# Two-layer diffusion backbone with a routed mixture of experts: order of work at the transitions

## The chip, the cores and the metric

The kernel runs on one core of a Trainium2 chip. The metric is the device time of one execution in microseconds (us). Three executions of the kernel before took 1502.72, 1504.95 and 1509.10 us; the median, 1504.95 us, is the time before.

A core has a matrix engine (TensorE, PE in the profile, with its weight loads as PEld), a vector engine (VectorE, DVE), an engine for functions of one operand (ScalarE, ACT), GpSimd (POOL), which here issues transfers, and SyncE (SP), which only issues transfers. The engines run their own instruction streams and meet at semaphores.

## The reference

Context tokens (256) and latent tokens (256), 1024 features each, go through two layers. In float32, cut to what matters:

```python
def layer(x, ctx, last):
    h  = modulate(rmsnorm(x, g1), sh1, sc1)          # adaLN: shift, scale, gate from silu(c) @ w_ada
    x  = x + ga1 * token_mixer(h, ...)               # attention and Fourier branch, gates, w_out
    h2 = modulate(rmsnorm(x, g2), sh2, sc2)
    aff = sigmoid(h2 @ w_router)                     # 16 experts, best group, top 2, weights to sum 1
    y = sum(gate[e] * ((silu(h2 @ w_gate[e]) * (h2 @ w_up[e])) @ w_down[e]) for e in range(16))
    x = x + ga2 * y
# the context tokens go the same way in layer 0; after layer 1: rmsnorm(x, g_final)
```

## The kernel before, in words

Activations lie feature by feature: `X` holds 8 tiles of 128 features by 512 tokens (`x_feat`; columns 0 to 255 context, 256 to 511 latent). A weight chunk is 128 x 1024 numbers (512 KB). SyncE loads it to `raw` (`w_raw`), ScalarE copies it rounded to `w_hi` (`split_hi`), VectorE subtracts to get `w_lo` (`split_lo`), and TensorE makes three products with them (`product`, lines 601 to 603). Chunks are numbered in the order of use; a chunk's buffer comes free, for SyncE's next load, once its `w_lo` is made (`lo_ready`). In the mixers the buffers hold 4 and later 8 chunks.

The order of each engine's work is written out by hand, once for each engine. Results in PSUM have seven banks in turn (`plan`, `take_tile`, `emptied`): the tile that is number n in the plan uses bank n mod 7 and waits until tile n - 7 has been emptied. Bank 7 stands apart.

Four places matter here.

**The start.** GpSimd loads the adaLN weights (`in_w_ada`) in blocks of four chunks; TensorE multiplies the first four blocks (16 chunks), ScalarE copies the sums out (`empty_ada`), TensorE turns them (`ada_turn`), VectorE makes shift and scale (`adaln`), and then, tile by tile, VectorE, ScalarE and VectorE make `xn`, `hf`, `h_hi` and `h_lo` (`norm`, `norm_apply`). The first product of step F waits for two tiles of `h_lo`. Meanwhile the first four chunks of `w_in` arrive and are split. When all eight tiles of `h_lo` are there, GpSimd writes 20 tiles of zeros (512 KB each) to `hsort`, `ybuf` and `yhalf` in device memory, and then loads adaLN block 5 and so on, one block at a time.

**The routing of layer 0** (`route`, `experts_tokens`). VectorE gives each token its rank within its expert. `picks(g)` compares ranks with slot numbers for four experts, `slot_ids` on TensorE multiplies that with the token numbers (line 1143), VectorE writes the `ids`, and GpSimd's `fetch(e)` gathers the rows of expert e from `hbuf`, where ScalarE's queue has put all tokens (`h_out`). TensorE turns the gathered rows of expert 0 (line 1166) and the expert loop begins.

**The transition between the layers** (`turn_results`, `side_sum`). The last expert of layer 0 isn't scattered and gathered: its result stays in `ytile` and is put in its tokens' places by a product with `place15` (`place_last`, line 902; the "held" expert). The other experts' rows are gathered by GpSimd into `y1` and `y2`, and VectorE weighs and adds them (`y_sum`). TensorE turns them onto the same bank (line 907), VectorE adds the bank to `X`, ScalarE squares it (`sq_latent`), TensorE sums the squares over the features (line 895), ScalarE takes the root, VectorE the reciprocal (`side_inverse`, line 1731), and tiles of `h_lo` follow for layer 1's step F. Between the eight additions to `X` and the reciprocal VectorE's stream has three `split_lo`.

**The end.** VectorE weighs the gathered rows of the two latent tiles (`gathered(0)`, `gathered(1)`, two instructions each on `y_last`), and takes the last expert's result out of PSUM (`result1(15)`, line 2169); TensorE adds that in the tokens' places (`put`, line 1281), and VectorE adds both (line 2272), before the last norm.

## Time and profile before

| | |
|---|---|
| median of three executions | 1504.95 us |
| the profiled execution's own time | 1510.52 us |
| its span, first to last instruction | 1508.6 us |
| PE busy | 1389.7 us, 92% |
| DVE, ACT, POOL busy | 798.7, 667.9, 170.6 us |
| chain that ended last: PE, DMA, DVE, ACT | 83%, 7%, 5%, 3% |
| granted TensorE clock, mean | 0.96 |

The span is a little shorter than the execution's time, by 1.9 us. TensorE is busy for 92% of the span, so what is left to take is its idle time, its work at the lower clock, and what it needn't do. The slices of the page show where these lie (each slice is 37.7 us; digits are tenths):

```profile
PE   4899999999998994999999996999998897999995
PEclk8899999999998996999999997999999898999998
DMA  9873564335872323699999984364341168999996
```

TensorE is less busy in slice 0 (the start), slice 15 (the routing of layer 0), slice 24 (the transition), and in the last one.

### The profile page before, as it was taken

How to read it: one execution, taken by the hardware profiler on the slowest of the kernel's cores; microseconds unless marked ns; L12 is line 12 of the kernel's file. 1: busy time of each engine (PE TensorE's matmuls, PEld its weight loads, DVE VectorE, ACT ScalarE, POOL GpSimd, SP SyncE). 2: the span in 40 equal slices, each digit the busy share in tenths (PEclk: the TensorE clock that was granted, in tenths of full speed). 3: DMA queues.
4: the chain of work that ended last, by engine and by line, in shares of the span. 5: the costliest groups of instructions: out<-in, count | busy, mean ns of one | idle time of the engine just before them, and what ended most of it. 6: DMA issues, size and time to landing. Idle time of an engine off the chain costs nothing.

```text
span 1508.6 us, 21616 instructions
## 1 busy us (share of the span) xinstructions
PE 1389.7 (92%) x8144; PEld 1055.6 (70%) x8144; DVE 798.7 (53%) x1317; ACT 667.9 (44%) x1105; POOL 170.6 (11%) x195
## 2 busy tenths in 40 slices
PE   4899999999998994999999996999998897999995
PEld 2677778885556873788888876998895695655651
DVE  1412354415774626899999976477328665111113
ACT  3532122334664315588888865563346633000001
POOL 5300110001320001041111111000000000000001
PEclk8899999999998996999999997999999898999998
DMA  9873564335872323699999984364341168999996
GB/s 361 312 304 126 196 237 154 97 98 187 256 228 85 97 99 134 211 397 382 397 380 373 365 325 161 98 184 151 99 126 57 57 224 306 415 415 415 415 415 257
DMA packets 117064, 361.92 MB, mean 240 GB/s; under 512 B 13938, under 2 KB 14259, under 8 KB 116338
## 3 DMA queue, kind: packets, MB, share of 16 engines
q1 hardware_dynamic: 91232, 272.81, 49.2%
q0 software_dynamic: 24992, 85.77, 15.8%
q10 hardware_dynamic: 754, 2.15, 0.4%
q8 instruction: 58, 0.95, 0.3%
q14 instruction: 28, 0.23, 0.0%
HBM read 341.38 MB, written 29.36 MB: 246 GB/s over the span
## 4 chain that ended last, share of the span: by engine, by line
PE 83%; DMA 7%; DVE 5%; ACT 3%; issue 1%; POOL 0%; ACTq 0%; SPq 0%; POOLq 0%; DVEq 0%
PE ps L601 18%; PE ps L603 18%; PE ps L602 18%; PE ps L1226 7%; PE ps L1248 3%; PE ps L877 3%; PE ps L1006 2%; PE ps L1029 2%; PE ps L1209 2%; DMA w_raw<-in_w_ada 2%; DMA ring<-in_w_e_down 1%; PE ps L1017 1%; DMA ring_h<-in_w_e_down 1%; PE ps L1166 1%; DMA w_raw<-in_w_in 1%
## 5 line engine op out<-in xcount | busy, mean ns | idle before, releaser
L597 DVE TENSOR_TENSOR w_lo<-w_raw,w_hi 128x1024 fp32r<-128x1024 f32 x224 | 270.6, 1223 | 322.9 <-ACT w_hi L593 321.4
L593 ACT ACTIVATE w_hi<-w_raw 128x1024 fp32r<-128x1024 f32 x224 | 235.7, 1058 | 333.1 <-PE ps L603 316.2
L601 PE MATMUL ps<-h_hi,w_hi 128*128 128x512 f32 (+1 forms) x704 | 249.6, 355 | 11.7 <-DVE h_lo L1768 6.4
L602 PE MATMUL ps<-h_lo,w_hi 128*128 128x512 f32 (+1 forms) x704 | 247.6, 352 | 0.0
L603 PE MATMUL ps<-h_hi,w_lo 128*128 128x512 f32 (+1 forms) x704 | 247.5, 352 | 0.0
L601 PEld LDWEIGHTS ps<-h_hi,w_hi 128*128 128x128 f32 x704 | 134.4, 191 | 34.1 <-DVE h_lo L1768 6.7
L603 PEld LDWEIGHTS ps<-h_hi,w_lo 128*128 128x128 f32 x704 | 134.3, 191 | 18.8
L602 PEld LDWEIGHTS ps<-h_lo,w_hi 128*128 128x128 f32 x704 | 134.4, 191 | 18.4
L597 DVE TENSOR_TENSOR w_lo_more<-w_raw,w_hi_more 128x1024 fp32r<-128x1024 f32 x96 | 114.6, 1222 | 4.0
L593 ACT ACTIVATE w_hi_more<-w_raw 128x1024 fp32r<-128x1024 f32 x96 | 101.0, 1060 | 22.8 <-PE ps L603 18.9
L564 POOL DMA_DIRECT2D w_raw<-in_w_ada x84 | 60.3, 727 | 338.0 <-PE ps L877 333.0
L1488 ACT ACTIVATE att_e<-ps,aneg 128x512 f32<-128x512 f32 (+1 forms) x96 | 58.2, 611 | 48.8 <-DVE aneg L1848 48.0
L1226 PE MATMUL ps<-ring,xT 128*64 128x256 f32 x560 | 65.3, 382 | 0.9 <-DMA ring<-in_w_e_up 0.9
L1226 PEld LDWEIGHTS ps<-ring,xT 128*64 128x64 f32 x560 | 40.2, 137 | 24.6 <-issue 6.1
L1847 DVE TENSOR_REDUCE amax<-ps 128x2 f32<-128x1024 f32 (+1 forms) x48 | 50.2, 1046 | 13.1 <-PE ps L1006 13.1
L601 PE MATMUL ps<-w_hi,xg_hi 128*128 128x512 f32 x128 | 52.7, 411 | 4.8 <-DVE xg_lo L2124 4.8
L1649 ACT ACTIVATE sg<-ps 128x256 f32<-128x256 f32 x16 | 6.1, 383 | 112.9 <-PE ps L1226 112.9
L1006 PE MATMUL ps<-qk 64*128 64x512 f32 (+1 forms) x192 | 49.0, 590 | 6.1 <-ACT att_e L1488 4.7
L1029 PEld LDWEIGHTS ps<-v_tok,att_at 128*128 128x128 f32 x320 | 39.5, 192 | 19.3 <-issue 13.3
L603 PE MATMUL ps<-w_hi,xg_lo 128*128 128x512 f32 x128 | 51.9, 406 | 0.0
L602 PE MATMUL ps<-w_lo,xg_hi 128*128 128x512 f32 x128 | 51.9, 406 | 0.0
L1029 PE MATMUL ps<-v_tok,att_at 128*128 128x128 f32 x320 | 48.4, 290 | 3.8 <-ACT att_at L1497 2.7
(325 smaller groups left out, 2558.5 us busy)
## 6 DMA issues: line engine op xcount, KB each, us to landing
w_raw<-in_w_ada POOLq DMA_DIRECT2D x84, 512.0 KB, 5.3
w_raw<-in_w_e_gate SPq DMA_DIRECT2D x64, 512.0 KB, 5.5
w_raw<-in_w_e_up SPq DMA_DIRECT2D x64, 512.0 KB, 7.7
w_raw<-in_w_e_down SPq DMA_DIRECT2D x64, 512.0 KB, 6.9
w_raw<-in_w_in SPq DMA_DIRECT2D x56, 512.0 KB, 3.8
ring<-in_w_e_up SPq DMA_DIRECT2D x40, 512.0 KB, 15.0
w_raw<-in_w_gate SPq DMA_DIRECT2D x32, 512.0 KB, 4.7
ring<-in_w_e_down SPq DMA_DIRECT2D x32, 512.0 KB, 15.3
```

The lines of the kernel that those rows point to most:

```text
L564: sp.dma_start(ada_slot(m), w_chunk(w_ada[layer], CK * ch, CW * g)).then_inc(ada_in[m if m < AF else m % AB], 16)
L593: act.activation(whi(n), raw[:, slot(n), :, :], ACT.Copy).then_inc(hi_ready, 1)
L597: dve.tensor_tensor(wlo(n), raw[:, slot(n), :, :], whi(n).bitcast(F32), ALU.subtract).then_inc(lo_ready, 1)
L601: pe.matmul(acc, sh, mh, start=first, stop=False, skip_group_check=True)
L602: pe.matmul(acc, sh, ml, start=False, stop=False, skip_group_check=True)
L603: return pe.matmul(acc, sl, mh, start=False, stop=last, skip_group_check=True)
L877: m = pe.matmul(ps[r0:r0 + AROWS, 7, 0:AC], at_g, ada_slot(m_)[:, k, half * AC:(half + 1) * AC], start=first, stop=last, skip_group_check= ...
L1006: m = pe.matmul(ps[:, 2 * (j % 2) + m_, 0:keys(q)], QK[d, h, q * P:(q + 1) * P], QK[d, HEADS + h, 0:keys(q)], start=True, stop=True)
L1029: m = pe.matmul(ps[:, 6, 0:P], AT[:, t % 2, k * P:(k + 1) * P], V[:, k, h * P:(h + 1) * P], start=k == 0, stop=k == nk - 1, skip_group_che ...
L1226: m = pe.matmul(ps[HC * half:HC * (half + 1), 0 if kind == "g" else 1, 0:DE // 2], xT1[:, (e // 2) % 2, kt, HC * (e % 2):HC * (e % 2 + 1)] ...
L1488: act.activation(E[:, b, m_, 0:keys(q)], ps[:, 2 * b + m_, 0:keys(q)], ACT.Exp, bias=aneg[:, b, m_:m_ + 1], scale=ATT_SCALE, accum_out=asu ...
L1847: link(dve.tensor_reduce(amax[:, b, :], ps[:, 2 * b:2 * b + 2, 0:keys(q)], AX.X, ALU.max))
```

## The change

At the start ScalarE copies the adaLN sums out ahead of the third and fourth `split_hi`, and makes the fourth inside the norm's loop; VectorE takes `rinv` out ahead of its splits and makes the third and fourth `split_lo` inside the loop. In the routing expert 0 is picked alone: its pick, its four products, its id and its fetch stand ahead of those of experts 1 to 3, which have a PSUM tile of their own. At the transition TensorE makes six of the held expert's products ahead of the wait for the gathered rows and the other two behind, and each sum of squares stands three turnings behind its tile. In layer 1 the same product and turning of the context rows stand in a function of their own, behind the wait. At the end `gathered(1)` stands ahead of `result1(15)`.

```diff
@@ the plan of PSUM tiles
             add_tile((i, "ids", 0), "dve")
+            add_tile((i, "ids", 1), "dve")
@@ GpSimd, routing
                 wait_emptied(pool, (i, "ids", 0))
-                for e in range(4):
+                fetch(0)
+                wait_emptied(pool, (i, "ids", 1))
+                for e in range(1, 4):
                     fetch(e)
@@ TensorE, transition
+        def turn_latents():
+            key = (1, "n1")
+            c0, c1, _ = side_cols["n1_1"]
+            for k in range(BANKS - 1):
+                take_tile(pe, ("yL", k))
+                last_expert("yL", k, 2, 4)
+            pe.wait_ge(y_sum, 2)
+            for k in range(KT + 3):
+                if k < KT:
+                    turn_rows("yL", k, 2, 4)
+                if 1 <= k < KT - BANKS + 2:
+                    take_tile(pe, ("yL", k + BANKS - 2))
+                    last_expert("yL", k + BANKS - 2, 2, 4)
+                if k == 3:
+                    take_tile(pe, key)
+                if k >= 3:
+                    pe.wait_ge(n_sq, KT * sq_order.index("n1_1") + k - 2)
+                    m = pe.matmul(bank(key)[:, c0:c1], ones, sqL[:, k - 3, :], start=k == 3, stop=k == KT + 2)
+                    m.then_inc(n_squ if k < KT + 2 else tile_done, 1)
...
-            if i:
-                side_sum("n1_1", (1, "n1"))
...
-            turn_results("yL", (2, 3))
+            turn_latents()
@@ TensorE, routing
             if i == 0:
-                key = (i, "ids", 0)
-                take_tile(pe, key)
-                slot_ids(0, bank(key)).then_inc(tile_done, 1)
+                for part, (e0, e1) in enumerate(((0, 1), (1, 4))):
+                    key = (i, "ids", part)
+                    take_tile(pe, key)
+                    pe.wait_ge(picked, part + 1)
+                    slot_ids(e0, e1, bank(key)).then_inc(tile_done, 1)
@@ ScalarE, norm_apply and start
                     act.activation(Hhi[:, k, :], hf[:, k % 2, :], ACT.Copy).then_inc(n_hi, 1)
+                    if k == 2:
+                        split_hi(act, 3)
...
-        for ch in range(4):
+        for ch in range(2):
             split_hi(act, ch)
         empty_ada(0)
+        split_hi(act, 2)
@@ VectorE, norm
+                if split and k in (1, 4):
+                    split_lo(dve, 2 if k == 1 else 3)
@@ VectorE, experts_tokens
             if i == 0:
-                slot_ids(0)
-                for ch in range(4):
+                picks(0, 1)
+                slot_ids(0, 0, 1)
+                picks(1, 4)
+                for ch in range(2):
+                    split_lo(dve, exp0[i] + ch)
+                slot_ids(1, 1, 4)
+                for ch in range(2, 4):
                     split_lo(dve, exp0[i] + ch)
                 return
@@ VectorE, start
-        for ch in range(4):
-            split_lo(dve, ch)
         wait_tile(dve, (0, "n1"))
         dve.tensor_copy(rinv[:, :], bank((0, "n1"))).then_inc(free_dve, 1)
         wait_emptied(dve, (0, "n1"))
+        for ch in range(2):
+            split_lo(dve, ch)
         adaln(0, 0, 0, 4, mod_a)
@@ VectorE, the end
                 gathered(0)
-                result1(NE - 1)
                 dve.wait_ge(y_in[3], 32 * DEPTH)
                 gathered(1)
+                result1(NE - 1)
```

Three places in the order of the instructions. VectorE at the start, before (x4 is four in a row; `rinv` is the norm's factor, `mod` and `sc` are adaLN's results, `xn` and `h_lo` the norm's tiles):

```order
L597 TENSOR_TENSOR w_lo<-w_raw,w_hi 128x1024 x4
L2059 COPY rinv<-ps 128x512
L1780 TENSOR_REDUCE mod_138<-ps 128x4x2 x4
L1785 TENSOR_TENSOR mod_138<-mod_138,vec_136 128x32
L1727 SCALAR_TENSOR_TENSOR sc_0_140<-mod_138,vec_136 128x16
L1765 TENSOR_TENSOR xn<-x_feat,rinv 128x512 x2
L1768 TENSOR_TENSOR h_lo<-hf,h_hi 128x512
```

VectorE at the start, now:

```order
L2092 COPY rinv<-ps 128x512
L598 TENSOR_TENSOR w_lo<-w_raw,w_hi 128x1024 x2
L1812 TENSOR_REDUCE mod_138<-ps 128x4x2 x4
L1817 TENSOR_TENSOR mod_138<-mod_138,vec_136 128x32
L1757 SCALAR_TENSOR_TENSOR sc_0_140<-mod_138,vec_136 128x16
L1795 TENSOR_TENSOR xn<-x_feat,rinv 128x512 x2
L598 TENSOR_TENSOR w_lo<-w_raw,w_hi 128x1024
L1800 TENSOR_TENSOR h_lo<-hf,h_hi 128x512
```

Two of the four splits have moved behind adaLN, one of them (the other is further down) between the second `xn` and the first `h_lo`.

VectorE in the routing of layer 0, before (`pick` holds the chosen slots, `ids` the token numbers, `xg_lo` the gathered rows' low part):

```order
L1973 TENSOR_TENSOR pick<-mrank,cst 128x4x512
L1979 TENSOR_SCALAR ids<-ps 128x4
L597 TENSOR_TENSOR w_lo<-w_raw,w_hi 128x1024 x4
L2124 TENSOR_TENSOR xg_lo<-ps,xg_hi 128x1024
L597 TENSOR_TENSOR w_lo_more<-w_raw,w_hi_more 128x1024 x2
```

And now:

```order
L2004 TENSOR_TENSOR pick<-mrank,cst 128x4x128
L2010 TENSOR_SCALAR ids<-ps 128x1
L2004 TENSOR_TENSOR pick<-mrank,cst 128x4x384
L598 TENSOR_TENSOR w_lo<-w_raw,w_hi 128x1024 x2
L2010 TENSOR_SCALAR ids<-ps 128x3
L598 TENSOR_TENSOR w_lo<-w_raw,w_hi 128x1024 x2
L2159 TENSOR_TENSOR xg_lo<-ps,xg_hi 128x1024
```

The pick of four experts has become one of one expert and one of three, and the id of expert 0 stands between them.

TensorE at the transition, before: the end of the turning, the sums and the first product of layer 1 (`y_130` is `y2`, the gathered rows; the first two rows stand eight times in turn):

```order
L902 MATMUL ps<-place_last,ytile 128x256
L907 MATMUL ps<-cst,y_130 128x128 x2
L895 MATMUL ps<-sq_latent,cst 128x256 x8
L601 MATMUL ps<-h_hi,w_hi 128x256
L602 MATMUL ps<-h_lo,w_hi 128x256
```

TensorE at the transition, now, from the first held product on:

```order
L902 MATMUL ps<-place_last,ytile 128x256 x6
L907 MATMUL ps<-cst,y_130 128x128 x4
L902 MATMUL ps<-place_last,ytile 128x256
L907 MATMUL ps<-cst,y_130 128x128 x2
L902 MATMUL ps<-place_last,ytile 128x256
L907 MATMUL ps<-cst,y_130 128x128 x2
L935 MATMUL ps<-sq_latent,cst 128x256
L907 MATMUL ps<-cst,y_130 128x128 x2
L935 MATMUL ps<-sq_latent,cst 128x256
```

Six held products stand together ahead of the turnings, and the sums of squares begin after the fourth turning instead of after the eighth; four of them end the sequence.

## Rows read from the trace of the kernel before

**Rows 1.** Timeline, 33 to 46 us; columns: start, us, engine, line, operation.

```profile
33.89 1.08 PE L877 MATMUL ps<-ada_more,cond 128*32 128x256 f32 x8 [0.93 <-DMA ada_more<-in_w_ada]
...
37.06 1.06 ACT L593 ACTIVATE w_hi<-w_raw 128x1024 fp32r<-128x1024 f32 x1 [1.03 <-DMA w_raw<-in_w_in]
...
38.53 0.66 PE L886 MATMUL ps<-cst,ada_row_h 128*128 128x128 f32 x2 [3.56 <-ACT ada_row_h L1444]
...
40.78 1.28 DVE L1765 TENSOR_TENSOR xn<-x_feat,rinv 128x512 f32<-128x512 f32 x2
...
45.74 0.79 PE L601 MATMUL ps<-h_hi,w_hi 128*128 128x512 f32 x1 [6.38 <-DVE h_lo L1768]
```

**Rows 2.** Windows: length, engines' busy time, PEclk, DMA share, GB/s.

```profile
45.00:50.00 5.00, 4.26 (x12) 3.40 (x13) 3.93 (x7) 4.90 (x10) 0.00 (x0) 0.60 1.03 387
50.00:55.00 5.00, 5.00 (x23) 4.00 (x22) 3.33 (x6) 4.90 (x11) 0.00 (x0) 1.00 0.12 43
915.00:920.00 5.00, 5.00 (x21) 4.50 (x21) 1.38 (x3) 1.25 (x3) 0.00 (x0) 0.56 0.28 113
```

**Rows 3.** Timelines: GpSimd from 54 us, TensorE to 100 us.

```profile
56.20 4.25 POOL L734 DMA_DIRECT2D hsort<-zrow  x8 [18.01 <-DVE h_lo L1768]
...
98.84 0.64 PE L877 MATMUL ps<-w_raw,cond 128*32 128x256 f32 x8 [1.35 <-DMA w_raw<-in_w_ada]
```

**Rows 4.** Timeline of the routing of layer 0, 583 to 602 us.

```profile
584.02 0.33 ACTq L1612 DMA_DIRECT2D hbuf<-h_tok  x1
584.23 2.29 DVE L1973 TENSOR_TENSOR pick<-mrank,cst 128x2048 fp32r<-128x2048 f32 x1
...
586.67 3.54 PE L1143 MATMUL ps<-tokr,pick 128*128 128x2 f32 x16 [3.72 <-DVE pick L1973]
590.25 0.16 DVE L1979 TENSOR_SCALAR ids<-ps 128x4 uint32<-128x4 f32 x1 [3.73 <-PE ps L1143]
...
591.33 1.17 POOL L760 DMA_INDIRECT xg<-hbuf,ids  x1 [131.96 <-DVE ids L1979]
...
597.09 1.96 PE L1166 MATMUL ps<-cst,xg 128*128 128x128 f32 x8 [6.88 <-DMA xg<-hbuf,ids]
```

**Rows 5.** Transfers: issues of 575 to 605 us, then tile ids.

```profile
hbuf<-h_tok ACTq DMA_DIRECT2D x4, 512.0 KB, 3.0
...
DMA to landing us min/median/max: 4.3/8.6/11.1
```

**Rows 6.** Timeline of GpSimd, 640 to 700 us.

```profile
655.88 4.84 POOL L760 DMA_INDIRECT xg<-hbuf,ids  x1 [0.30 <-issue]
```

**Rows 7.** Timeline between the two layers, 905 to 932 us.

```profile
913.25 1.22 PE L907 MATMUL ps<-cst,y 128*128 128x128 f32 x4 [6.49 <-DVE y L1727]
...
922.89 3.62 PE L895 MATMUL ps<-sq_latent,cst 128*128 128x256 f32 x16
...
923.50 3.49 DVE L597 TENSOR_TENSOR w_lo<-w_raw,w_hi 128x1024 fp32r<-128x1024 f32 x3
...
926.55 0.47 ACT L1430 ACTIVATE std<-ps,epst 128x256 f32<-128x256 f32 x1 [2.52 <-PE ps L895]
927.06 1.75 DVE L1731 RECIPROCAL rinv<-std 128x256 f32<-128x256 f32 x1
```

**Rows 8.** GpSimd's last issue, then tile y_last's transfers.

```profile
1482.81 0.94 POOL L809 DMA_INDIRECT y_last<-yhalf,loc  x1 [0.30 <-issue]
...
DMA to landing us min/median/max: 7.2/9.3/10.8
```

**Rows 9.** Timeline of the last stretch, 1495 to 1509 us.

```profile
1496.66 0.69 DVE L2169 TENSOR_TENSOR ytile<-ps,ga_half 128x512 f32<-128x512 f32 x1 [4.73 <-PE ps L1248]
1497.27 1.28 DVE L1727 SCALAR_TENSOR_TENSOR y_last<-y_last,gates,token_major 128x1024 f32<-128x1024 f32 x1
...
1497.41 1.99 PE L1281 MATMUL ps<-ytile,put_back 64*128 64x512 f32 x8 [0.80 <-DVE ytile L2169]
...
1499.90 2.36 DVE L2272 TENSOR_TENSOR y_last<-ps,y_last 128x1024 f32<-128x1024 f32 x2
```

More of the change, by code:

```diff
@@ L894, in side_sum, with last_expert @@
                 pe.wait_ge(n_sq, KT * sq_order.index(name) + k + 1)
-                m = pe.matmul(bank(key)[:, c0:c1], ones, (sqL if name == "n1_1" else sq1)[:, k, :], start=k == 0, stop=k == KT - 1)
+                m = pe.matmul(bank(key)[:, c0:c1], ones, sq1[:, k, :], start=k == 0, stop=k == KT - 1)
                 m.then_inc(n_squ if k < KT - 1 else tile_done, 1)
-        def turn_results(side, ts):
-            for k in range(KT):
-                take_tile(pe, (side, k))
-                pe.matmul(bank((side, k))[:, ts[0] * P:(ts[-1] + 1) * P], ytile[:, 1, k * P:(k + 1) * P],
-                          place15[:, ts[0] * P:(ts[-1] + 1) * P], start=True, stop=False, skip_group_check=True)
-                if k == 0:
-                    pe.wait_ge(y_sum, 2 if side == "yL" else 4)
-                for t in ts:
-                    m = pe.matmul(bank((side, k))[:, t * P:(t + 1) * P], y2[:, t, k * P:(k + 1) * P], ident,
-                                  start=False, stop=True, skip_group_check=True)
-                m.then_inc(tile_done, 1)
+        def last_expert(side, k, t0, t1):
+            pe.matmul(bank((side, k))[:, t0 * P:t1 * P], ytile[:, 1, k * P:(k + 1) * P], place15[:, t0 * P:t1 * P],
+                      start=True, stop=False, skip_group_check=True)
@@ new lines, in turn_rows, with turn_context @@
+        def turn_rows(side, k, t0, t1):
+            for t in range(t0, t1):
+                m = pe.matmul(bank((side, k))[:, t * P:(t + 1) * P], y2[:, t, k * P:(k + 1) * P], ident,
+                              start=False, stop=True, skip_group_check=True)
+            m.then_inc(tile_done, 1)
+        def turn_context():
+            pe.wait_ge(y_sum, 4)
+            for k in range(KT):
+                take_tile(pe, ("yC", k))
+                last_expert("yC", k, 0, 2)
+                turn_rows("yC", k, 0, 2)
@@ L1137, in _, with slot_ids @@
             m.then_inc(tile_done, 1)
-            def slot_ids(g, acc):
-                pe.wait_ge(picked, g + 1)
-                for e in range(4):
+            def slot_ids(e0, e1, acc):
+                for e in range(e0, e1):
                     for t in tl:
-                        m = pe.matmul(acc[:, 2 * e:2 * e + 2], pick[:, t, 4 * g + e, :], tokr[:, t, :],
+                        m = pe.matmul(acc[:, 2 * (e % 4):2 * (e % 4) + 2], pick[:, t, e, :], tokr[:, t, :],
                                       start=t == tl[0], stop=t == tl[-1], skip_group_check=True)
@@ L1308, in _ @@
                 turn_hidden(NE - 1)
-                pe.wait_ge(picked, 5)
+                pe.wait_ge(picked, 6)
                 for t in range(4):
@@ L1968, in experts_tokens, with picks, slot_ids @@
             chosen = pick if i == 0 else pick1
-            iota = spread(cs(C_IOTA, cap).unsqueeze(1).unsqueeze(1), [P, nt, 4, cap])
-            def picks(g):
-                ex = slice(4 * g, 4 * g + 4)
-                dve.tensor_tensor(chosen[:, t0:, ex, :], spread(mrank[:, t0:, ex].unsqueeze(3), [P, nt, 4, cap]), iota,
+            def picks(e0, e1):
+                iota = spread(cs(C_IOTA, cap).unsqueeze(1).unsqueeze(1), [P, nt, e1 - e0, cap])
+                dve.tensor_tensor(chosen[:, t0:, e0:e1, :], spread(mrank[:, t0:, e0:e1].unsqueeze(3), [P, nt, e1 - e0, cap]), iota,
                                   ALU.is_equal).then_inc(picked, 1)
-            def slot_ids(g):
-                key = (i, "ids", g)
+            def slot_ids(part, e0, e1):
+                key = (i, "ids", part)
                 wait_tile(dve, key)
-                dve.tensor_scalar(ids[:, 0:4], bank(key)[:, 0:8:2], float(FAR), None, ALU.add).then_inc(free_dve, 1)
-            picks(0)
+                dve.tensor_scalar(ids[:, e0:e1], bank(key)[:, 2 * e0:2 * e1:2], float(FAR), None, ALU.add).then_inc(free_dve, 1)
             if i == 0:
-                slot_ids(0)
-                for ch in range(4):
+                picks(0, 1)
[5 more added lines that the diff above has]
+                for ch in range(2, 4):
                     split_lo(dve, exp0[i] + ch)
                 return
-            for g in range(1, 4):
-                picks(g)
+            for g in range(4):
+                picks(4 * g, 4 * g + 4)
         def later_picks(g):
```

9 lines of the change are left out of this document (5 added, 4 removed).

## The prediction, as it stood before the result

> **What bounds the kernel now.** I read the share of busy time first: TensorE works for 92% of the span, and the chain of waits runs through it for 83%. So the order of the other engines counts only where TensorE stands still. The slices show four such places, and they are the ones the change touches; for each I read the timeline and asked which wait ends last.
>
> At the start TensorE's last adaLN product of the first sixteen begins at 33.89 us and ends at 34.97, but its turning of the sums begins only at 38.53, released by ScalarE's copy; VectorE reaches the first `xn` at 40.78 and the first product of step F begins at 45.74 after 6.38 us of idleness [rows 1]. The reader is to see that nothing but order held ScalarE back: the copy stood behind the last of four splits, 37.06 to 38.1, whose chunk arrived late.
>
> In the routing the first pick (2.29 us), TensorE's sixteen products (3.54 us), the ids, GpSimd's issue at 591.33 and the transfer follow one another, and TensorE waits 6.88 us, until 597.09, for the gathered rows [rows 4]. Between the layers TensorE waits until 913.25 for the weighed rows (6.49 us), turns, sums from 922.89, and VectorE's reciprocal begins at 927.06 [rows 7]. At the end VectorE has two instructions of 1.28 us for `gathered(1)` between the last expert's result and the final addition at 1499.90 [rows 9].
>
> Elsewhere I read no change: in the expert loop of layer 0 TensorE is fed without a gap, and the weights of layer 1's experts are released by that layer's own merge. A microsecond won ahead of these stages moves them as they stand.
>
> **The start.** Now the copy stands behind two splits and can begin when the sixteenth product ends, 34.97. The turning then begins at about 35.5 (before, 0.5 after the copy's start) instead of 38.53 [rows 1]. VectorE no longer has `rinv` between the turning and adaLN, which took 0.7 us of the path, so the first `xn` comes at 36.9, 3.85 us earlier than 40.78, and the first F product at 41.9. The split put between the second `xn` and the first `h_lo` (a third of 3.49 us [rows 7], 1.2) is hidden by ScalarE's three instructions on the first tile, during which VectorE has nothing; without that cover it would cost 1.2. The second tile of `h_lo`, on which F's first product waits, comes before ScalarE's fourth split. That split (1.0 us, as at 37.06) makes the later tiles later, but F's first chunk is 24 products, of which 12 run in 4.3 us and the next ones at 23 in 5 us [rows 2], nearly 7 us in all, and TensorE does not see it.
>
> GpSimd sees it. Its writes of zeros begin at 56.20, once the eighth tile of `h_lo` is there [rows 3]; they will begin 3.85 - 0.95 = 2.9 us earlier. Up to then the transfer engines have next to nothing to do (share 0.12 in 50 to 55 us [rows 2]); after it they are full, and the last chunk of adaLN block 5, which queues behind the zeros, lets TensorE go on at 98.84, after 1.35 us of idleness [rows 3]. So this stall ends 2.9 us earlier, not 3.85: what is late next is the transfer. I take 2.9. The bounds are 2.0 (the fourth gate chunk, whose load is now issued some 6 us later, delays the queue by most of its own transfer) and 3.9 (the queue drains earlier with the products).
>
> **The routing.** The pick of one expert is a quarter of 2.29, 0.6 to 0.7 us with its overhead, so it ends at 584.9. Four of the sixteen products of 3.54 us are 0.9 with the start, so the id is written by 586.25 instead of 590.4 [rows 4]. GpSimd issued 0.9 after the id; alone that would give 587.2, 4.2 earlier. But GpSimd first waits for all tokens in `hbuf`: their last write is issued at 584.02 [rows 4] and lands 3.0 later [rows 5], at 587.0, and with the same 0.9 the fetch begins at 588.0, 3.3 earlier. So the write of the tokens is late next. From the issue to TensorE's start it was 5.8 us, beside SyncE's first expert loads; the fastest gather landed after 4.3 [rows 5]. These loads are released by the splits, and the first split now ends 1.1 us after the issue, where it ended about 0.2 after it, so I take 0.3 off: 3.6. Bounds: 2.4 (an hbuf write that lands a microsecond later) and 5.4 (4.2 plus 1.2 for the fastest landing). The new work is hidden: the pick of three (1.75) and two splits (2.3) end at 590.3, the twelve products end at 590.8, the second ids at 591.0, the other two splits at 593.3, all before the rows arrive (593.5) and before VectorE's `xg_lo` (596.8). The new wait for the second ids has behind it on VectorE only those two splits; on GpSimd, fetches 1 to 3, still a little earlier than before.
>
> On GpSimd's issue one rule can be weighed. Its issue took 1.17 us at 591.33 [rows 4], but 4.84 at 655.88 [rows 6], both beside VectorE's splits. I take 1.17, the nearest row; the dear end is a rival below. The Trainium skill, SBUF — State Buffer, section "Who interferes with whom", says that a `tensor_tensor` with both inputs in SBUF can hold up GpSimd's reads only, and infers that descriptors, which are written, go on. By that rule pick and splits leave the issue at its short time and the sum as it is; the row with 4.84 does not bear the rule out as the whole story, so the rival keeps its chance.
>
> **The transition.** The held products are eight units of 0.85 us at the low clock or 0.44 at the full one (a sum, sixteen passes for eight in 3.62, is 0.45 [rows 7]). Six of them go to a stretch in which TensorE is idle anyway. Between the first turning's end and the last sum seventeen units are left of twenty-two. The granted clock was at its lower level, 1.2 GHz, until 919.4 (0.56 in 915 to 920 [rows 2]). If it is so again, the first turning ends at 914.3, six units at 0.85 take us to 919.4, seven more at 0.44 to 922.45, where the eighth turning ends: only 0.44 us earlier than 922.89. The sums would be done 2.2 us earlier, but the sums are not what is late next. VectorE adds the eighth tile, makes three splits from 923.50 on (3.49 us) and starts the reciprocal at 927.06, at the moment when ScalarE's root is ready (926.55 + 0.47) [rows 7]. The two were tied; the splits stay. The gain is therefore that of the eighth turning: 0.44 us with the low stretch of 6.1 us, 1.7 if it ends after about 3.3 (in 45 to 50 us it lasted from 45.74 to about 49.0, PEclk 0.60 [rows 2]), 3.3 if the clock never fell. The idle stretch ahead of the rows shrinks from 6.5 us by the five products added, 2.2, to about 4.3, and I expect the clock to fall still. I take 1.0, between the first two; bounds 0.4 and 3.3.
>
> **The end.** GpSimd's last gather is issued at 1482.81, and such a transfer lands after at most 10.8 us [rows 8], so at the latest at 1493.6; `gathered(1)`, 2 x 1.28, then ends by 1496.2, ahead of 1496.66, where the last expert's result can be taken [rows 9]. The final addition then waits for the first half of TensorE's `put` (1.99 us from 1497.41 [rows 9]), to about 1498.5, instead of 1499.90: 1.4. Bounds 0.5 (it waits for both halves) and 1.5.
>
> **Priced at nothing:** the additional PSUM tile moves every later tile by one bank, and a tile still waits for the one seven before it. The context rows' turning has its wait one product earlier, for rows weighed long before.
>
> **The sum.** 2.9 + 3.6 + 1.0 + 1.4 = 8.9 us, bounds 2.0 + 2.4 + 0.4 + 0.5 = 5.3 and 3.9 + 5.4 + 3.3 + 1.5 = 14.1. The profiled execution took 1510.5 (span 1508.6), so it would take 1501.6. It stands 5.6 above the median of 1504.95; from the median I get 1496.0.
>
> **The rivals.**
> - *The clock stays up at the transition.* For it: six products where one stood fill 2.2 us of the idle stretch. Against: 4 us and more of idleness are left, and TensorE had stood still for 6.4 us when it began step F at the lower level [rows 1, 2]; a shorter one is not shown to be harmless. It gives 3.3 instead of 1.0: 1493.7.
> - *The stall behind the zeros swallows the start.* For it: full transfer engines from 56 to beyond 98.84, weight loads that now ask earlier for the same engines, and the fourth gate chunk loaded later. Against: the idle transfer engines before. The start then gives nothing: 1498.9.
> - *GpSimd's issue is long.* For it [rows 6]; against it the issue at 591.33 [rows 4]. It costs 4.84 - 1.17 = 3.7: 1499.7.
> - *Slower: SyncE's loads overtake adaLN block 5.* Place: the full stretch up to 98.84. The loads that follow F's splits are issued some 3.9 us earlier, the block only as GpSimd gets through its zeros. Each chunk ahead of the block costs 512 KB at 387 GB/s [rows 2], 1.35 us. The other three terms give 6.0, so it decides from the fifth chunk on; with eight chunks (all the buffers) the time is 1504.95 - 6.0 + 10.8 = 1509.8. Against it: a load needs a free buffer, and these come at TensorE's pace, as before.
>
> **How the numbers follow.** Chances: forecast 0.57, clock 0.12, stall 0.14, issue 0.13, slower 0.04. The likeliest gives 1496.0. The range is 1491 to 1502: below, the clock rival with the better end of the routing; above, the smallest sum (5.3) with the 2 us by which medians here can differ. Half a percent, 7.5 us, is about what a measurement of this kernel can tell from no change; 1497.4 is that line. The forecast lies 1.4 beyond it, so I give it three quarters of its chance (0.43) as faster; the clock rival all (0.12); stall and issue a fifth (0.05): 0.60 faster, 0.36 the same, 0.04 slower.
>
> **What would show it.** First F product near 41.9 and the stall's end near 95.9; if that stays at 98.8, the start gave nothing. GpSimd's first fetch at 588 less the start's gain, with about 5.2 us to TensorE. Between the layers the reciprocal right behind the three splits, with the root waiting for it by 1.5 us or more. At the end the final addition about 1.1 us behind the put's start. I am wrong if TensorE has a new wait in step F or in the first two experts, or if one of the four differences lies outside its bounds.

## The result, and the profile after

The changed kernel took 1504.86 us (median of 12 runs, 1498.13 to 1508.99); the kernel before, beside it on the same chip, 1507.66 (12 runs, 1502.72 to 1512.51). The two medians are 2.8 us apart; the ratio, estimated from all the single runs, is 0.9969 with a 95% interval of 0.9955 to 0.9983, which is 4.7 us faster, between 2.6 and 6.8. In a second comparison (12 runs) the ratio was 0.9973, 0.9956 to 0.9990, 4.1 us. The forecast was 1496.0, a gain of 8.9 us. The sign was right, the gain about half of what I said, and the time lies outside the range. A part of the distance in microseconds is the kernel before itself, 2.7 us above the three runs I started from; but the forecast as a ratio, 1496.0 / 1504.95 = 0.9941, lies outside the interval too. The profiled execution took 1505.17 us (span 1503.2) against 1510.5 (1508.6).

The page of the changed kernel, one row of the forty slices of 37.6 us (tenths of full clock).

```profile
PEclk8999999999998996899999998999999998999998
```

Nothing in it tells where 4 us went. For that I compared the start of the same product in both traces all along the program. The shift (after minus before, TensorE) was:

| place (time before) | shift, us |
|---|---|
| first F product (45.74) | -3.90 |
| end of F's chunks (93.12) | -4.23 |
| behind adaLN block 5 (105.10) | +0.45 |
| attention output, layer 0 (469.65; 493.21) | +0.82; +1.60 |
| first expert's turning, layer 0 (597.09) | +0.31 |
| expert loop (700.05) | +2.31 |
| rows' turning between the layers (913.25) | +1.75 |
| layer 1, F (944.07) | -0.48 |
| layer 1, behind attention (1165.06) | -1.65 |
| layer 1, routing (1240.03) | -3.25 |
| put back (1497.41) | -4.15 |

So the start's 3.9 us were won as foretold and were gone 60 us later. Not every later move is an edit's. From 944 to 1497 us, where only the context rows' turning and the PSUM banks differ, this profile gains 3.67 us; the second profile of the same kernel has -0.38 and -0.15 there, so no gain. The end adds its 1.24 us only behind the last row. The rest is read stage by stage.

**The start and what followed.** TensorE, changed kernel (columns of all timelines: start, length, engine, line, operation, in brackets the idle time before and its releaser):

```profile
35.36 0.66 PE L889 MATMUL ps<-cst,ada_row_h 128*128 128x128 f32 x2 [0.74 <-ACT ada_row_h L1473]
...
41.84 0.79 PE L602 MATMUL ps<-h_hi,w_hi 128*128 128x512 f32 x1 [5.65 <-DVE h_lo L1800]
...
92.75 0.64 PE L880 MATMUL ps<-w_raw,cond 128*32 128x256 f32 x8 [0.80 <-DMA w_raw<-in_w_ada]
94.78 0.64 PE L880 MATMUL ps<-w_raw,cond 128*32 128x256 f32 x8 [1.39 <-DMA w_raw<-in_w_ada]
96.50 1.08 PE L880 MATMUL ps<-w_raw,cond 128*32 128x256 f32 x8 [1.08 <-DMA w_raw<-in_w_ada]
```

The turning comes 3.17 us earlier and the first F product 3.90 [rows 1]. But the four chunks of adaLN block 5 no longer make TensorE wait 1.57 us in all (0.22, and the 1.35 of [rows 3]), but 0.80 + 1.39 + 1.08 = 3.27, and the last eight products take 1.08 us where they took 0.64 [rows 3]. The longer time of the same operation is the clock's. Windows of the changed kernel, then of the kernel before (columns: length, busy time of PE, PEld, DVE, ACT, POOL, PEclk, DMA share, GB/s):

```profile
95.00:100.00 5.00, 3.92 (x22) 2.23 (x15) 0.00 (x0) 0.00 (x0) 1.42 (x2) 0.59 1.02 382
100.00:105.00 5.00, 5.00 (x18) 3.98 (x17) 0.00 (x0) 1.33 (x2) 0.00 (x0) 0.73 0.34 133
```

```profile
95.00:100.00 5.00, 3.43 (x38) 1.41 (x37) 1.23 (x1) 2.34 (x2) 2.33 (x4) 1.00 0.81 263
100.00:105.00 5.00, 5.00 (x23) 4.08 (x22) 0.00 (x0) 1.77 (x3) 0.52 (x1) 1.00 1.00 372
```

TensorE is busy for all of 100 to 105 us in both, but issues 18 products where it issued 23: it ran in part at 1.2 GHz. The stall ends at 96.50 instead of 98.84, so of 4.23 us the wait takes 1.9; the slower products behind it take another 2.8.

**The routing**, changed kernel:

```profile
585.73 0.33 ACTq L1642 DMA_DIRECT2D hbuf<-h_tok  x1
585.95 0.69 DVE L2004 TENSOR_TENSOR pick<-mrank,cst 128x512 fp32r<-128x512 f32 x1
...
587.40 0.16 DVE L2010 TENSOR_SCALAR ids<-ps 128x1 uint32<-128x1 f32 x1 [0.76 <-PE ps L1167]
...
590.71 1.74 POOL L761 DMA_INDIRECT xg<-hbuf,ids  x1 [130.81 <-DMA hbuf<-h_tok]
...
597.40 1.95 PE L1193 MATMUL ps<-cst,xg 128*128 128x128 f32 x8 [5.33 <-DMA xg<-hbuf,ids]
```

The first id is there 1.61 us behind the pick's start instead of 6.18, yet GpSimd fetches only at 590.71, released by the DMA of the rows. From pick to turning it is 11.45 us; before it was 597.09 - 584.23 = 12.86 [rows 4]. The seven profiles with this routing and this write of the rows have 9.85 to 12.11, on average 11.1; the five with the old routing 12.28 to 12.86, on average 12.4.

Part of this is lost again behind it. The shift goes from +0.31 at the first turning to +2.31 at 640 us, without a wait that is longer than before. Windows of the kernel before, then of the changed one:

```profile
602.00:607.00 5.00, 5.00 (x16) 3.96 (x15) 5.00 (x5) 1.95 (x3) 0.00 (x0) 0.67 0.70 236
```

```profile
602.00:607.00 5.00, 5.00 (x12) 3.91 (x13) 5.00 (x4) 2.25 (x3) 0.00 (x0) 0.50 0.73 220
```

The low clock lasts longer there, and again behind the second expert's rows. The nine profiles with the new routing lose up to 2.1 us in this stretch (three of them nothing), the four other kernels without it up to 0.7. Why is open.

**The transition and the end**, changed kernel; VectorE and ScalarE at the transition, then the last stretch:

```profile
915.00 2.04 PE L907 MATMUL ps<-cst,y 128*128 128x128 f32 x8 [2.16 <-DVE y L1757]
...
922.46 0.61 PE L907 MATMUL ps<-cst,y 128*128 128x128 f32 x4
...
923.50 3.48 DVE L598 TENSOR_TENSOR w_lo<-w_raw,w_hi 128x1024 fp32r<-128x1024 f32 x3
...
924.83 0.47 ACT L1459 ACTIVATE std<-ps,epst 128x256 f32<-128x256 f32 x1 [0.79 <-PE ps L935]
926.91 1.74 DVE L1761 RECIPROCAL rinv<-std 128x256 f32<-128x256 f32 x1
...
931.69 0.58 PE L602 MATMUL ps<-h_hi,w_hi 128*128 128x256 f32 x1 [6.90 <-DVE h_lo L1772]
```

```profile
1491.09 1.28 DVE L1757 SCALAR_TENSOR_TENSOR y_last<-y_last,gates 128x1024 f32<-128x1024 f32 x1
1492.52 0.69 DVE L2204 TENSOR_TENSOR ytile<-ps,ga_half 128x512 f32<-128x512 f32 x1
...
1493.26 1.99 PE L1308 MATMUL ps<-ytile,put_back 64*128 64x512 f32 x8 [0.80 <-DVE ytile L2204]
...
1494.51 2.35 DVE L2307 TENSOR_TENSOR y_last<-ps,y_last 128x1024 f32<-128x1024 f32 x2 [1.30 <-PE ps L1308]
```

The root is ready at 925.30 and waits 1.6 us for the three splits. From the rows' turning to the first product of layer 1 it is 16.69 us, before 931.86 - 913.25 = 18.61 (913.25 is in [rows 7]). At the end the final addition begins 1.25 us behind the put's start instead of 2.49 [rows 9].

### The profile page after: what moved, and what is told of

It reads as the page before. It is cut to its first block, busy times and chain, and to the rows that moved or that the text cites. A ratio compares the mean times of both kernels' runs of the same rounds, so it can differ in the third digit from the quotient of the medians.

```text
span 1503.2 us, 21620 instructions
## 1 busy us (share of the span) xinstructions
PE 1392.1 (93%) x8144; PEld 1057.7 (70%) x8144; DVE 797.8 (53%) x1319; ACT 667.7 (44%) x1105; POOL 170.4 (11%) x195
## 3 DMA queue, kind: packets, MB, share of 16 engines
q10 hardware_dynamic: 754, 2.15, 0.4%
## 4 chain that ended last, share of the span: by engine, by line
PE 83%; DMA 6%; DVE 5%; ACT 4%; issue 1%; ACTq 0%; POOL 0%; SPq 0%; DVEq 0%; POOLq 0%
PE ps L602 19%; PE ps L604 18%; PE ps L603 18%; PE ps L1253 7%; PE ps L1275 3%; PE ps L880 3%; PE ps L1056 2%; DMA w_raw<-in_w_ada 2%; PE ps L1033 2%; PE ps L1236 2%; DMA ring<-in_w_e_down 1%; DMA ring_h<-in_w_e_down 1%; PE ps L1193 1%; PE ps L1044 1%; DMA w_raw<-in_w_in 1%
## 5 line engine op out<-in xcount | busy, mean ns | idle before, releaser
L602 PEld LDWEIGHTS ps<-h_hi,w_hi 128*128 128x128 f32 x704 | 134.6, 191 | 35.5 <-DVE h_lo L1772 7.3
L880 PE MATMUL ps<-w_raw,cond 128*32 128x256 f32 x672 | 48.9, 390 | 4.1 <-DMA w_raw<-in_w_ada 4.1
```

The costliest lines, as they stand in the source:

```text
L602: pe.matmul(acc, sh, mh, start=first, stop=False, skip_group_check=True)
L880: m = pe.matmul(ps[r0:r0 + AROWS, 7, 0:AC], at_g, ada_slot(m_)[:, k, half * AC:(half + 1) * AC], start=first, stop=last, skip_group_check= ...
```

## The experiments

Theory A: the start's gain is made and then lost at adaLN block 5, whose loads stand in GpSimd's queue behind 20 writes of zeros; the routing is held by the rows' write, the transition by the splits. Theory B: the missing gain is the chance of the clock's low stretches, which lie otherwise from run to run. Theory C: the DMA engines are full from 55 to 100 us, and any order stalls there. All ratios are against the kernel before on the same chip; a ratio times 1509 gives the microseconds. Each interval reaches about 2 us to either side, so a difference of 1 or 2 us between two edited kernels is inside the noise.

**The start part alone.**

```
 the kernel before, with only:
-        for ch in range(4):
+        for ch in range(2):
             split_hi(act, ch)
         empty_ada(0)
+        split_hi(act, 2)
 ... and the matching splits of VectorE
```

> The kernel before with the change's start part alone (splits of the first weight chunks behind the adaLN sums). Theory A (the start gain is made and then lost at adaLN block 5, whose weights stand behind the 20 zero writes, and by the clock that falls after that longer stall): first F product 3.9 us earlier, idle before adaLN block 5 3 to 3.5 us instead of 1.57, a low-clock stretch of about 7 us right behind it, nothing left at 105 us; time within 0.7 us of before (1507 beside 1507.5). Theory B (the missing gain is run-to-run chance of clock stretches, the start part keeps its gain): time 2.5 to 4 us below before and no low clock between 95 and 105 us.

1508.64 us, ratio 0.9999 (0.9985 to 1.0013): nothing. TensorE, start alone, at adaLN block 5:

```profile
94.20 0.64 PE L877 MATMUL ps<-w_raw,cond 128*32 128x256 f32 x8 [1.18 <-DMA w_raw<-in_w_ada]
96.21 0.64 PE L877 MATMUL ps<-w_raw,cond 128*32 128x256 f32 x8 [1.37 <-DMA w_raw<-in_w_ada]
```

First F product 41.78 (3.96 earlier), 2.55 us of waiting, then PEclk 0.68 in 95 to 100 us; at 105 us 1.08 were left, where A had said none, and the profile ended at +0.06 through low stretches further on. A holds on the time and on what becomes of the gain. Its two sizes were too large: it had 3 to 3.5 us of waiting, and a longer low stretch.

**The change without its start part.**

```
 the changed kernel, with the lines of the start as they were before:
-        for ch in range(2):
+        for ch in range(4):
             split_hi(act, ch)
```

> The changed kernel with the start part undone (routing, transition and end parts stay). Theory A: as fast as the changed kernel or up to 0.7 us faster, 4.5 to 5.5 us below before; stall at adaLN block 5 as before (1.6 us), clock high behind it. Theory B: 2.5 to 4 us slower than the changed kernel, about 1 to 2 us below before.

1505.22 us, ratio 0.9978 (0.9963 to 0.9993), 3.3 us below before: A had said 4.5 to 5.5, B 1 to 2, so it decides for neither. The distance to the changed kernel, some 1 us, is within what the intervals leave open. In its profile the first F product came at 45.84, the stall was 0.46 us (A had said 1.6, as before; TensorE came 1.3 us later to it than in the kernel before), and PEclk stayed at 1.00 behind it.

**Block 5 ahead of the zeros.**

```
+        load_ada(pool, 5)
         for r in range(T // P, ROWS // P):
             pool.dma_start(hsort[...], zrow[:, :])
 ...
-                for b in range(5, AG):
+                for b in range(6, AG):
                     load_ada(pool, b)
```

> The changed kernel with GpSimd issuing the four loads of adaLN block 5 ahead of the 20 zero writes. Theory A: the stall at about 94 us goes (3.3 us) and with it the low clock behind it; at 105 us PE stands 3.5 to 4.5 us ahead of the kernel before; time 3 to 4.5 us below the changed kernel, near 1500.5 beside 1507.5 before, unless block 6 or a chunk's weights now wait for the zeros (then a stall of 1 to 3 us further on, between 105 and 125 us). Theory C (the DMA queues are simply full from 55 to 100 us, order does not matter): the stall stays 2 to 3.5 us at another load of the same stretch and the time stays within 1 us of the changed kernel.

1502.64 us, ratio 0.9962 (0.9946 to 0.9978). GpSimd, then TensorE and a window of this kernel:

```profile
66.89 2.88 POOL L565 DMA_DIRECT2D w_raw<-in_w_ada  x4 [29.49 <-PE ps L881]
69.71 4.29 POOL L736 DMA_DIRECT2D hsort<-zrow  x8
```

```profile
91.33 1.93 PE L881 MATMUL ps<-w_raw,cond 128*32 128x256 f32 x32
```

```profile
95.00:100.00 5.00, 5.00 (x24) 4.10 (x23) 0.00 (x0) 2.75 (x4) 0.33 (x1) 1.00 1.03 412
```

The 32 products of the block run in one piece, the clock stays up, and the DMA engines are just as full (share 1.03). That is against C, which had the stall stay: it was the order, not the traffic. The time alone would not say so, as C had it within 1 us of the changed kernel. The loads are issued at 66.89, as in the changed kernel (66.58); they were late only because the zeros were ahead of them. The Trainium skill, DMA: Bandwidth & Descriptors, section "Queues, rings and completion order", says that each DMA engine takes turns between the queues that have work for it; by that rule SyncE's loads get past GpSimd's zeros while GpSimd's own do not. The trace of the changed kernel agrees: GpSimd's first load of block 5, issued at 66.58, landed at 91.2, and a load that SyncE issued at 77.52 landed at 86.0. At 105 us TensorE was 6.21 us ahead of before; I had said 3.5 to 4.5 and had forgotten that the old kernel's own stall (1.57 us and its slow products) goes too. The timed gain on the changed kernel, about 1 us, is less than that expected and less than the profile's 3.4; only its sign fits.

**Blocks 5 and 6 ahead of the zeros.**

```
+        load_ada(pool, 5)
+        load_ada(pool, 6)
         (the zero writes)
```

> The changed kernel with the loads of adaLN blocks 5 and 6 both issued ahead of the zero writes, so that the zeros start when block 5 has been used (about 92 us) and fall into the stretch where the DMA engines are idle. Theory A: as b5_first or up to 0.5 us better, no stall until 130 us; the weight chunks of 60 to 100 us land sooner; 3.5 to 4.5 us below the changed kernel. Theory C: since the traffic itself is moved, the stall goes here too (3 to 4 us below the changed kernel), while b5_first keeps it: that difference tells A and C apart.

1502.37 us, ratio 0.9958 (0.9943 to 0.9973); 5.73 us ahead at 105 us. The zeros begin at 95.60 and lie in a stretch where the engines had been idle. It is not to be told from the run before it, and like it stays short of what I had expected (3.5 to 4.5 us below the changed kernel; it was 1.7). Once block 5 is ahead, these runs show no further gain from the place of the traffic.

**That order alone, and with the start part.** Both edits put the loads of blocks 5 and 6 ahead; the second adds the start part shown above.

> The kernel before with GpSimd's loads of adaLN blocks 5 and 6 ahead of the zero writes. Theory A (in it the same queue order costs only the 1.57 us stall and 0.64 us of products): PE 1.6 to 2.3 us ahead at 105 us, 1.5 to 2.3 us below before. Theory C (the earlier start would have lost its gain to traffic in general): no gain, within 0.7 us.

> The kernel before with the change's start part and that order of loads together. Theory A: the start part is worth its 3.6 to 4 us once the loads no longer wait behind the zeros: 5.3 to 6.2 us ahead at 105 us, 5 to 6.2 us below before. Theory B (the start part is worth nothing at the end wherever its stall goes): 1.5 to 2.5 us below before, as the order alone.

Order alone: 1508.58 us, 0.9996 (0.9983 to 1.0009), 0.6 us, although its profile was 1.68 ahead at 105 us and 2.66 at the end. With the start part: 1505.46, 0.9972 (0.9959 to 0.9985), 4.2 us; its profile was 5.16 ahead at 105 us. The start part is thus worth 3.6 us on top of the order (some 2.8 either way by the two intervals), beside 0.2 (some 2.1 either way) without it. The two worths differ by 3.4, with 3.5 either way: the timings alone just fail to show that the order makes the difference, and the profiles (5.16 - 1.68 = 3.5 us of the start left at 105 us with the order, -0.45 to 3.3 without) are what supports it. Three sizes were below what A said (0.6 for 1.5 to 2.3; 4.2 for 5 to 6.2; 5.16 for 5.3 to 6.2), and the first is what C had; the difference, on which A and B part, is as A said. B's 1.5 to 2.5 for the second lies outside the interval of 2.3 to 6.2 but for its edge.

**The routing part alone** (hunks of `pick`, `ids` and `fetch` only).

> The kernel before with the change's routing part alone (first expert's tokens picked and fetched by itself). Theory A (the first fetch is ready at its ids but must wait for the last write of the normalized rows to land, over 4 us after its issue): from the first pick to the first turning of fetched tokens 11.3 to 11.6 us beside 12.86 before, GpSimd's first fetch released by the DMA of those rows, not by the ids; time 1.2 to 1.7 us below before. Theory B (the write lands in 3 us as its median said and the lag in the changed kernel was chance): 9.2 to 10 us from pick to turning, released by the ids, 3 to 3.6 us below before.

1506.75 us, ratio 0.9990 (0.9976 to 1.0005), 1.5 us. The rows' write and the first fetch:

```profile
585.34 0.33 ACTq L1617 DMA_DIRECT2D hbuf<-h_tok  x1
585.55 0.69 DVE L1977 TENSOR_TENSOR pick<-mrank,cst 128x512 fp32r<-128x512 f32 x1
...
590.31 1.74 POOL L761 DMA_INDIRECT xg<-hbuf,ids  x1 [130.67 <-DMA hbuf<-h_tok]
...
597.19 1.95 PE L1171 MATMUL ps<-cst,xg 128*128 128x128 f32 x8 [5.52 <-DMA xg<-hbuf,ids]
```

Again released by the rows, 4.97 us behind their last issue; pick to turning 11.64. A holds; the time interval reaches up to 3.6 and does not exclude B by itself, the releaser does.

**The rows written by SyncE, in halves.**

```
-                    if half and i == 0:
-                        wait_emptied(act, key)
-                        act.dma_start(hbuf[t * P:(t + 1) * P, :], rows).then_inc(h_out, 16)
 ... SyncE, ahead of the second expert's weights:
+                    for half in range(2 * e):
+                        for t in tiles[i]:
+                            wait_emptied(sp, (i, "h2", t, half))
+                            sp.dma_start(hbuf[t * P:(t + 1) * P, half * CW:(half + 1) * CW],
+                                         h2tok[:, t, half * CW:(half + 1) * CW]).then_inc(h_out, 16)
```

> The changed kernel with the normalized rows written by SyncE's queue in eight half-row pieces, each as soon as its half is copied, instead of ScalarE issuing four whole rows. Theory A: ScalarE's copies end 0.7 to 1.2 us earlier, the last and smaller write lands about 588 to 588.5 (relative to a first pick at 586), the first fetch goes at 588 to 589 instead of 590.7; first turning 1.5 to 2.5 us earlier relative to the pick, 1.5 to 2.5 us below the changed kernel. Theory B (what the fetch waits for is not the rows' landing): first fetch unmoved, time the same within 0.7 us.

1502.83 us, ratio 0.9961 (0.9946 to 0.9975):

```profile
576.65 4.02 SPq L663 DMA_DIRECT2D hbuf<-h_tok  x8
581.85 0.69 DVE L2006 TENSOR_TENSOR pick<-mrank,cst 128x512 fp32r<-128x512 f32 x1
583.70 0.16 DVE L2012 TENSOR_SCALAR ids<-ps 128x1 uint32<-128x1 f32 x1 [1.16 <-PE ps L1172]
...
584.78 1.70 POOL L766 DMA_INDIRECT xg<-hbuf,ids  x1 [128.38 <-DVE ids L2012]
...
590.01 1.96 PE L1198 MATMUL ps<-cst,xg 128*128 128x128 f32 x8 [1.64 <-DMA xg<-hbuf,ids]
```

The fetch is now released by the id, 0.92 us behind it, and from pick to turning it is 8.16 us: 3.3 less than in the changed kernel's profile, 4.7 less than before, and below all seven profiles without this edit (9.85 to 12.11). The last piece, half the size, landed 3.1 us after its issue. That is more than I had said for this stage (1.5 to 2.5), and the time only some 1.2 us below the changed kernel, which the intervals don't tell from nothing or from 3.3. The halves and the other queue were not tried apart.

**The transition part alone** (`turn_results` split, sums woven in).

> The kernel before with the change's part at the transition between the layers alone (held expert's products ahead of the wait for rows, sums of squares woven in behind the turning). Theory A: from the row wait's end to the first layer-1 product 16.6 to 17 us beside 18.6 before, with the three splits right ahead of the reciprocal; 1.5 to 2.3 us below before. Theory B (the gain seen in the changed kernel was the clock's, whose low stretch there happened to end early): 17.6 to 18.6 us, 0 to 1 us below before.

1507.31 us, ratio 0.9992 (0.9977 to 1.0007), 1.2 us. From the rows' turning (914.56) to layer 1's first product (932.40) 17.84 us, inside B's 17.6 to 18.6 and outside A's 16.6 to 17; the time lies between the two. The three splits are right ahead of the reciprocal as A says, but how much the products themselves win depends on the clock. Windows of this kernel, then of the changed one:

```profile
916.00:919.00 3.00, 3.00 (x12) 2.64 (x12) 1.27 (x3) 0.94 (x3) 0.00 (x0) 0.50 0.41 166
919.00:922.00 3.00, 3.00 (x18) 2.83 (x17) 0.97 (x2) 1.04 (x3) 0.00 (x0) 0.78 0.00 0
```

```profile
916.00:919.00 3.00, 3.00 (x14) 2.77 (x14) 1.25 (x3) 0.83 (x2) 0.00 (x0) 0.59 0.84 340
919.00:922.00 3.00, 3.00 (x23) 2.85 (x22) 1.65 (x4) 1.39 (x4) 0.00 (x0) 1.00 0.00 0
```

The same order of products there, 18 against 23 in the second window. The stage won 0.8 us here, 1.9 in the changed kernel's profile. The seven profiles with the new order and all three splits in place have 16.69 to 17.97 us, on average 17.6; the five with the old order 17.1 to 18.6, on average 18.2. The changed kernel's first profile was the best of its kind.

**Two splits behind the reciprocal.**

```
-                for ch in range(1, 4):
-                    split_lo(dve, n0 + ch)
+                split_lo(dve, n0 + 1)
                 side_inverse("n1_1")
 ...
+                    if k in (3, 5):
+                        split_lo(dve, n0 + (2 if k == 3 else 3))
```

> The changed kernel with two of the three weight splits at the layer transition moved behind the reciprocal of the root, into the loop that normalizes. Theory A (VectorE's splits hold the reciprocal by 1.6 us): the reciprocal starts 0.1 to 0.3 us behind the root's end, first layer-1 product 1.4 to 1.7 us earlier, kept to the end; 1.2 to 1.7 us below the changed kernel. Rival: the splits, now inside the loop, delay the products of chunks 2 and 3 by as much, nothing left at 945 us and the time unchanged.

1501.77 us, ratio 0.9958 (0.9943 to 0.9974), about 1.7 below the changed kernel, a distance that the intervals don't tell from nothing:

```profile
916.92 0.61 PE L907 MATMUL ps<-cst,y 128*128 128x128 f32 x4
...
919.29 0.47 ACT L1459 ACTIVATE std<-ps,epst 128x256 f32<-128x256 f32 x1 [0.79 <-PE ps L935]
919.80 1.75 DVE L1761 RECIPROCAL rinv<-std 128x256 f32<-128x256 f32 x1 [0.62 <-ACT std L1459]
...
924.59 0.58 PE L602 MATMUL ps<-h_hi,w_hi 128*128 128x256 f32 x1 [5.34 <-DVE h_lo L1772]
```

The reciprocal is released by the root. From the eighth turning to the first product it is 7.67 us; it was 931.69 - 922.46 = 9.23 in the changed kernel. In the changed kernel and in every other profile with the new order and the three splits the root waited 1.6 us. The 1.56 us were kept in the products behind it (7.48 ahead of the changed kernel at 944 and at 1140 us): in the profile the rival, that chunks 2 and 3 would pay, falls.

**The changed kernel once more.**

> The changed kernel unchanged, beside the others of this call, since the profiles so far lose 0 to 3.4 us to the clock behind the stall at adaLN block 5 from run to run. Theory A: 4 to 5.5 us below before; stall of 1.6 to 3.3 us at adaLN block 5; PE between 3.4 us ahead of and 0.5 us behind the kernel before at 105 us.

1504.49 us, 0.9973 (0.9956 to 0.9990). Same program, another profile: the stall at block 5 was 2.93 us, TensorE 0.86 ahead at 105 us (0.45 behind in the first), pick to turning 10.72 (11.45), rows' turning to layer 1 17.54 (16.69). So a single profile places a stage to about a microsecond.

**All three corrections together.**

> The changed kernel with all three corrections: loads of blocks 5 and 6 ahead of the zero writes, rows written by SyncE in halves, two weight splits behind the reciprocal. If they add (theory A): 1.6 + 1.2 to 3.3 + 1.6 us, that is 4.4 to 6.5 us below the changed kernel, 9 to 11 us below before (1498 to 1500). If the clock takes them back (rival): 1.5 to 3 us below the changed kernel, near 1502.

1495.02 us (six runs), ratio 0.9907 (0.9887 to 0.9926): 14 us below before, some 9.5 below the changed kernel. It beats both, A by more than its 9 to 11. Its stages are those of the single runs; TensorE and VectorE of this kernel:

```profile
92.32 1.93 PE L887 MATMUL ps<-w_raw,cond 128*32 128x256 f32 x32
...
579.19 0.69 DVE L2008 TENSOR_TENSOR pick<-mrank,cst 128x512 fp32r<-128x512 f32 x1
...
587.25 1.95 PE L1200 MATMUL ps<-cst,xg 128*128 128x128 f32 x8 [1.55 <-DMA xg<-hbuf,ids]
```

Block 5 without a stall, and 8.06 us from pick to turning. The shift against before was -5.23 at 105 us, -8.45 in the expert loop, -11.09 at 944 and at 1140, and then -12.38 at 1165 and -14.13 at 1240. Up to 1140 this is what A said (9 to 11). The last 3 us of this profile are the clock's: behind layer 1's attention the kernel before had PEclk 0.86 in 25 us of the same work, the combined one 1.00. Windows of before, then of the combined kernel:

```profile
1140.00:1165.00 25.00, 22.48 (x112) 12.71 (x112) 21.83 (x49) 17.46 (x52) 0.00 (x0) 0.86 0.07 22
```

```profile
1129.00:1154.00 25.00, 21.25 (x122) 12.73 (x124) 22.89 (x53) 18.38 (x55) 0.00 (x0) 1.00 0.07 21
```

Why it stayed up there is not settled; no edit touches that stretch, and the changed kernel's first profile had the same 1.00 there while its second and the start alone had 0.86.

## Why the prediction was wrong, step by step

| part | forecast | in profiles | timed alone |
|---|---|---|---|
| start | 2.9 | -0.45 to 3.3 left at 105 us | 0.2 (-2.0 to 2.3) |
| routing | 3.6 | 1.4 on average | 1.5 (-0.8 to 3.6) |
| transition | 1.0 | 0.6 on average (1.9 in the first) | 1.2 (-1.1 to 3.5) |
| end | 1.4 | 1.24 | not tried alone |
| sum | 8.9 | | 4.7 (2.6 to 6.8), the whole change |

(The start's profiles are the five with it and the old order of loads; the averages are those given above, 12.4 less 11.1 and 18.2 less 17.6, before rounding. The timed parts and the end's 1.24 make 4.1, beside 4.7 for the whole.) Two steps failed, by about 2.7 and 2.1 us; within the noise they cover the missing 4.2.

*The start, right up to 93 us.* Turning at 35.36 (said 35.5), first `xn` at 36.88 (36.9), first F product at 41.84 (41.9), zeros 2.95 us earlier (2.9). **The step that failed is to take the stall's earlier end for the gain: "So this stall ends 2.9 us earlier, not 3.85", and then "I take 2.9".** The end itself was right in size: 96.50 instead of 98.84, 2.34 earlier and inside my bounds. But products that arrive 4.2 us sooner make that stall longer (1.57 to 3.27 us), and I put what the granted clock does behind a longer stall at nothing. In the changed kernel's two profiles and in that of the start alone the waits added up to 3.27, 2.93 and 2.55 us, PEclk was 0.59, 0.66 and 0.68 in 95 to 100 us, and -0.45, 0.86 and 1.08 us were left at 105. In two others with the same start (rows by SyncE, splits moved) TensorE had run longer at the low clock behind step F's first product (PEclk 0.54 and 0.51 in 42 to 47 us, against 0.73, 0.67 and 0.64), came later, waited 2.11 and 1.58 us, the clock stayed at 1.00, and 2.9 and 3.3 us were kept. So most of the loss came with the clock behind the stall, which differed between profiles with the same start. My rival "the stall behind the zeros swallows the start", at 0.14, is what the timing of the start alone shows, and its remedy was in the code I had read: GpSimd's own order. With that order the stall was gone in all five profiles that have it.

*The routing.* That the rows' write would be "late next" was right. **The failed step is its price: "lands 3.0 later, at 587.0, and with the same 0.9 the fetch begins at 588.0".** In all seven profiles with this program GpSimd issued 4.96 to 4.99 us behind the last issue, not 3.9. The reaction of 0.9 was right. The 3.0 was wrong: it is the median of the four writes [rows 5], and GpSimd waits for the last. The transfers view of the last issue alone has the same line in the kernel before and in the changed kernel:

```profile
hbuf<-h_tok ACTq DMA_DIRECT2D x1, 512.0 KB, 4.1
```

The three writes ahead of it landed after 2.6 to 3.1 us. So 1.1 us were missed that stood in the trace before; why the last of four equal writes takes longer no run shows. The rest is the transfer: from GpSimd's issue to TensorE it took 6.69 us (said 5.8 less 0.3), and 5.1 to 7.35 in the others. My lower bound, 2.4, allowed for a microsecond on the write alone. GpSimd's issue itself took 1.08 to 2.15 us, so the rival with 4.84 did not come, but a small form of it may have: where the issue took 1.74 to 2.15, TensorE began 6.7 to 7.35 us behind it, where it took 1.08, 5.1 to 6.0. By the rule of the Trainium skill, SBUF — State Buffer, section "Who interferes with whom", pick and splits leave the issue alone; VectorE's splits ran beside the short issues and the long ones alike, which fits it. What makes an issue longer no run here shows.

*The transition* came out near its working: the splits, not the sums, hold the reciprocal, by 1.6 us ("1.5 us or more"), and the products' gain varies with the granted clock, 0.6 us on average for 1.0. The rival that the clock never falls did not come: PEclk was 0.59 in 916 to 919 us.

*The end* was right to 0.2 us: `gathered(1)` ended at 1492.37, just before VectorE took the expert's result, and the addition began 1.25 us behind the put's start (said 1.1).

*The slower rival* did not come: from the first write of zeros to the stall's end it was 98.84 - 56.20 = 42.64 us before and 96.50 - 53.25 = 43.25 now, so block 5 came 0.6 us later behind the zeros, whatever the cause.

## What to carry to other kernels

A gain upstream of a stall is not kept by the stall's end: ask how long the engine now stands, what the clock does behind it, and who is ahead of the late load in its own queue. Moving that load past bulk writes went with a start part worth 3.6 us where it had been worth 0.2, though each of the two is known only to 2 or 3 us. When the waited-for event is the last of several DMA writes, price it from that write's own landing, not from the median of the group: here 4.1 against 3.0 us. An idle queue that issues the write in pieces, as they are ready, took that wait off the path.

## What the runs showed that I had not expected

Of four equal writes of 512 KB to DRAM, issued a microsecond apart by ScalarE's queue, the last landed after 4.1 us in the kernel before and in the changed one, the others after 2.6 to 3.1. GpSimd's next instruction came 0.9 us after the landing, the same as the 0.92 behind a VectorE instruction. And the same program ran with the granted clock high or low over the same stretch from one profile to the next: in the changed kernel's two, 0.73 and 1.00 in 100 to 105 us, and 1.00 and 0.86 in the 25 us behind layer 1's attention. That moves a profile's ledger by up to 3 us without any edit.
